# A hybrid decoder trunk on one core: w_in's column pairs in another order, and RWKV's side work moved along the program

## What was changed

The pairs of w_in after the convolution's come in the order lora columns, keys, values, receptances. The products of the decay gates and the a gates (12 of 18) and the sums of squares of the keys are issued beside pairs 23 and 24; the squares are taken of the keys on ScalarE with the gain as scale. The last pair (receptances) is token-shifted for the samples at once and for the prompt later. The key factor is made on ScalarE (`kf`). The splits of attention and convolution outputs, the receptances' decay, and the bonus product move into the five-level loop; the bonus sums move into the group norm. w_out's loads wait for the third state transition.

```diff
-        for lo, hi, shift in ((0, 6, 0), (6, 15, 10), (15, 16, 0), (16, 25, -10)):
+        for lo, hi, shift in ((0, 6, 0), (6, 15, 10), (15, 16, 0), (16, 22, -7), (22, 25, -16)):
...
     def sp_out(sp):
+        sp.wait_ge(S("transitions_out"), 3)
...
-            23: [lambda: pe_collect_values(pe, 0), lambda: pe_sample_values(pe, 1)],
-            24: [lambda: pe_collect_values(pe, 1), lambda: pe_sample_values(pe, 2)],
+            23: [lambda: pe_collect_values(pe, 0), lambda: pe_sample_values(pe, 1), lambda: pe_key_sums(pe),
+                 lambda: pe_gate(pe, (0, 1))],
+            24: [lambda: pe_gate(pe, (8, 9, 10, 11))],
...
                 products(pe, xH, xL, CK * k, CK, 2 * (i % 2), k == 0, k == 3, IN, IN_PER, i, k)
+                if i == 24 and k < 3:
+                    pe_gate(pe, (2 * k + 2, 2 * k + 3))
...
+    def dve_gates(dve):
+        v = nc.vector
+        dve_last_samples(dve)
         for j in range(RT):
+            dve.wait_ge(S("gates_out"), 2 * j + 1)
             v.tensor_tensor_scan(lc[:, j, 0:T], rst[:], sw[:, j, 0:T], 0.0, ALU.mult, ALU.add
                                  ).then_inc(S("decay_logs"), 1)
+        dve.wait_ge(S("head_spread"), 1)
+        for j in range(RT):
+            v.scalar_tensor_tensor(kk[:, j, :], ps[:, SPREAD[j], 0:N], vec("kk", j), pkr[:, j, :], ALU.mult, ALU.mult
+                                   ).then_inc(S("kk_made"), 1)
...
+        dve.wait_ge(S("key_terms"), 2 * RT)
+        link(v.tensor_tensor(pkr[:, :, T:N], pkr[:, :, T:N], kf[:, :, T:N], ALU.mult), dve)
...
+        v.tensor_tensor(bk[:, :, :, C:3 * C], pairs(bT), pairs(gr), ALU.mult).then_inc(S("decayed"), 1)
...
     def dve_inverse(dve):
...
         dve_level(dve, 0)
+        dve_keys(dve)
+        dve.wait_ge(S("grams_made"), 2)
         dve_gram(dve, 2, Aq[0], SL, 4)
+        dve_grown_keys(dve)
...
+        dve_last_tokens(dve)
+        dve_reads(dve)
         for lv in range(LEVELS):
...
             if lv == 0:
+                dve_split_attention(dve)
+                dve_sample_out(dve)
+                dve_split_conv(dve)
...
+            if lv == 2:
+                dve_bonus(dve)
+                dve_split_samples(dve)
...
         pe_group_sums(pe, 0)
...
+        pe_bonus(pe, 0)
         pe_group_squares(pe, 0)
         pe_group_sums(pe, 1)
         pe_group_spread(pe, 0)
+        pe_bonus(pe, 1)
```

More of the change, by code:

```diff
@@ L202, in build @@
     G = RT * N * 4
-    PR = PB + 12 * N * 4
-    aT = at("aT", [P, RT, N], F32, PB)
+    F0 = PB + 32 * N * 4
+    L0 = F0 + G
+    aT = at("aT", [P, RT, N], F32, M0 + 27456)
     bT = at("bT", [P, RT, N], F32, PB + G)
-    F0 = PB + 32 * N * 4
-    gg = at("gg", [P, RT, N], F32, F0)
+    ksq = at("ksq", [P, RT, N], F32, PB + G)
+    gg = at("gg", [P, RT, N], F32, M0 + 21120)
     bv = at("bv", [P, RT, N], F32, M0 + 33792)
[L209 to L215, removed]
+    sw = at("sw", [P, RT, N], F32, L0)
+    aa = at("aa", [P, RT, N], F32, L0 + G)
+    kk = at("kk", [P, RT, N], F32, L0 + 2 * G)
+    lc = at("lc", [P, RT, N], F32, L0 + 3 * G)
+    kf = at("kf", [P, RT, N], F32, 0)
+    rd = at("rd", [P, RT, N], F32, G)
+    gr = at("gr", [P, RT, N], F32, M0 + 10560)
     lora = at("lora", [P, 2, RW], F32, M0 + 4224)
-    dif = at("dif", [P, 2, N], F32, E0 + 5344)
+    dif = at("dif", [P, 2, N], F32, E0 + 6144)
+    dif24 = at("dif24", [P, 2, N], F32, E0 + 12544)
     rst = at("rst", [P, T], F32, E0 + 12544)
-    hd = at("hd", [P, 22], F32, E0 + 14624)
-    hs = at("hs", [H, RW], F32, M0 + 21120)
+    hd = at("hd", [P, 22], F32, E0 + 14656)
+    hs0 = at("hs0", [H, RW], F32, A0 + 29696)
+    hs = at("hs", [H, RW], F32, M0 + 5760)
     hn = at("hn", [H, N], F32, E0 + 13568)
+    pvs = at("pvs", [P, 4, NB], F32, E0 + 8256)
+    picked = at("picked", [P, 96], F32, E0 + 7712)
+    omk = at("omk", [P, RT], F32, K0 + 5248)
     S1 = at("S1", [96, C, C], F32, 16384)
@@ L242, in build @@
     Zq = Wq = [zz[:, n * H:n * H + H, :] for n in range(2)]
-    FQ_AT, TOKA_AT = (1, 2), (9, 10)
+    FQ_AT, TOKA_AT = (3, 4), (1, 2)
     Aak = Fq = inner_slots(*FQ_AT)
     toka = inner_slots(*TOKA_AT)
[L246 to L250, removed]
+    Xq = [m.rearrange("p (i t) c -> p i t c", t=2) for m in inner_slots(7, 8)]
+    Aq = inner_slots(0, 6)
+    Qq = inner_slots(9, 10)
+    UV = [early[:, 0:H, :], early[:, H:2 * H, :]] + inner_slots(5) + [last_uv[:]]
+    AR_AT, KB_AT = (7, 0, 3, 4), (8, 10, 6, 9)
     AR, KB = inner_slots(*AR_AT), inner_slots(*KB_AT)
-    states = [inner[:, k:k + RT, :] for k in (9 * H, 9 * H + RT, 10 * H)] + [ST[:]]
+    states = [inner[:, k:k + RT, :] for k in (H, H + RT, 2 * H)] + [ST[:]]
     lr = at("lr", [P, 2, RT, 2 * C], F32, PB)
@@ L507, in act_in @@
             21: [lambda: act_sample_exp(act)],
-            23: [lambda: act_load_values(act, (3, 4, 5)), lambda: act_sample_values(act, 0)],
-            24: [lambda: act_load_values(act, (6, 7)), lambda: act_sample_values(act, 1)],
+            22: [lambda: act_bend(act)],
+            23: [lambda: act_load_values(act, (3, 4, 5)), lambda: act_sample_values(act, 0),
+                 lambda: act_key_squares(act)],
+            24: [lambda: act_load_values(act, (6, 7)), lambda: act_sample_values(act, 1),
+                 lambda: act_key_root(act), lambda: act_gate(act, range(10))],
         }
@@ L924, in dve_conv_in, with dve_conv_taps @@
         v.tensor_copy(zo[:, 2:10, :].rearrange("p c r -> p r c"), pc[:, :, T:N]).then_inc(S("conv_state"), 1)
-    def dve_conv_taps(dve):
-        for i in (2, 1, 0):
+    def dve_conv_taps(dve, taps):
+        for i in taps:
             back = 2 - i
@@ L949, in dve_conv_samples, with mu, keep_shift, mix @@
         v.tensor_tensor(pu, pu, pb, ALU.mult).then_inc(S("conv_made"), 1)
+    def mu(j):
+        return vcol[:, 0, VA["mu"] + j:VA["mu"] + j + 1]
+    def keep_shift(dve, q):
+        j, s = 2 * column_pair(q) - 12, seat(q)
+        nc.vector.tensor_copy(shc[:].rearrange("p (c r) -> p r c", r=20)[:, j:j + 2, :], pj[:, s:s + 2, T - 1:N]
+                              ).then_inc(S("shift_columns"), 1)
+    def mix(dve, q, d, cols):
+        v, j, s = nc.vector, 2 * column_pair(q) - 12, seat(q)
+        for i in range(2):
+            v.scalar_tensor_tensor(pj[:, s + i, cols], d[:, i, cols], mu(j + i), pj[:, s + i, cols], ALU.mult, ALU.add
+                                   ).then_inc(S("mixed"), 1)
     def dve_token_shift(dve, steps):
         v = nc.vector
-        if steps[0] == 15:
-            dve.wait_ge(S("values_used"), 1)
         for q in steps:
-            j = 2 * column_pair(q) - 12
-            x = px[:, j:j + 2]
+            j, s = 2 * column_pair(q) - 12, seat(q)
+            x = pj[:, s:s + 2]
             dve.wait_ge(S("projected"), q + 1)
@@ L969, in dve_token_shift, with dve_last_samples, dve_last_tokens @@
             dve.wait_ge(S("shift_columns"), q - 14)
-            for i in range(2):
-                v.scalar_tensor_tensor(x[:, i, :], dif[:, i, :], vcol[:, 0, VA["mu"] + j + i:VA["mu"] + j + i + 1],
-                                       x[:, i, :], ALU.mult, ALU.add).then_inc(S("mixed"), 1)
+            mix(dve, q, dif, slice(0, N))
+    def dve_last_samples(dve):
+        q = MT // 2 - 1
+        j, s = 2 * column_pair(q) - 12, seat(q)
+        dve.wait_ge(S("projected"), q + 1)
+        dve.wait_ge(S("mixed"), 2 * (q - 15))
+        keep_shift(dve, q)
+        link(nc.vector.tensor_tensor(dif[:, :, T:N], shT[:, j:j + 2, :], pj[:, s:s + 2, T:N], ALU.subtract), dve)
+        dve.wait_ge(S("shift_columns"), q - 14)
+        mix(dve, q, dif, slice(T, N))
+    def dve_last_tokens(dve):
+        v, q = nc.vector, MT // 2 - 1
+        s = seat(q)
+        x = pj[:, s:s + 2]
+        dve.wait_ge(S("head_spread"), 1)
+        dve.wait_ge(S("decay_logs"), 6)
+        linked([
+            v.tensor_tensor(dif24[:, :, 1:T], x[:, :, 0:T - 1], x[:, :, 1:T], ALU.subtract),
+            v.tensor_scalar(dif24[:, :, 0:1], x[:, :, 0:1], -1.0, None, ALU.mult),
+        ], dve)
+        mix(dve, q, dif24, slice(0, T))
     def dve_split_conv(dve):
         v = nc.vector
-        dve.wait_ge(S("sample_kv_out"), 16 * 8)
+        dve.wait_ge(S("grams_made"), 6)
         dve.wait_ge(S("conv_head"), 1)
-        dve.wait_ge(S("conv_made"), 1)
         v.tensor_tensor(mixL[:, 10:16, :], pu, mixH[:, 10:16, :].bitcast(F32), ALU.subtract
@@ L1159, in act_sample_exp, with act_keep_picked, act_split_samples @@
                                  ).then_inc(S("sample_exp"), 1)
+    def act_keep_picked(act):
+        act.wait_ge(S("values_collected"), 3)
+        act.wait_ge(S("mixed"), 20)
+        nc.scalar.activation(picked[:, 0:32], ps[:, 5, 0:32], ACT.Copy).then_inc(S("values_out"), 1)
+        nc.scalar.activation(picked[:, 32:96], ps[:, 5, 64:128], ACT.Copy).then_inc(S("values_out"), 1)
     def act_split_attention(act):
-        act.wait_ge(S("values_collected"), 3)
         nc.scalar.activation(mixH[:, 0:4, 0:T], pq[:, :, 0:T], ACT.Copy).then_inc(S("attention_head"), 1)
```

(264 more changed lines are left out.)

184 lines of the change are left out of this document (95 added, 89 removed).

## What the kernel has to compute

```python
p = rms_norm(x) @ w_in              # [attn q,k,v | rwkv r,k,v,w,a,g | conv u,B,C]
xm = p_rwkv + (prev - p_rwkv) * mu  # token shift
decay = exp(-exp(-softplus(-(w0 + tanh(wl) @ w2)) - 0.5))
a = sigmoid(a0 + al @ a2);  g = sigmoid(gl) @ g2
kk = kr * k_k;  kk = kk / max(sqrt(sum(kk * kk)), 1e-12)    # per head
kmod = kr * (1 + (a - 1) * k_a)
y, wkv_new = wkv7_scan(wkv0, r, decay, kmod, v, -kk, kk * a)
y = (y - mean(y)) * rsqrt(var(y) + eps) * ln_w + ln_b       # per head
bonus = sum(r * kmod * r_k) * v
y_rwkv = (y + bonus) * g
mix = concat([o_att, y_rwkv, y_conv]) @ w_out
```

## The kernel as it stood

| what | value |
|---|---|
| median of 3 runs | 2160.91 us (2160.15 to 2162.11) |
| the profiled execution's own time, its span | 2158.34 us, 2156.6 us |
| TensorE busy | 2087.8 us (97%) |
| VectorE, ScalarE, GpSimd busy | 1175.5, 876.1, 198.3 us |
| chain that ended last | PE 91%, DVE 5%, ACT 1%, DMA 1% |

### Profiler output for the unedited kernel

How to read it: one execution, slowest core, us unless ns; L and a number is a source line. 1 busy time by engine, 2 the same in 40 slices (tenths; PEclk the granted TensorE clock), 3 DMA queues, 4 the chain that set the end, 5 groups by cost and what they waited for, 6 DMA issues and landing times.

```text
span 2156.6 us, 44699 instructions
## 1 busy us (share of the span) xinstructions
PE 2087.8 (97%) x18380; PEld 2048.8 (95%) x18380; DVE 1175.5 (55%) x1204; ACT 876.1 (41%) x984; POOL 198.3 (9%) x176
## 2 busy tenths in 40 slices
PE   6999999999999999999997979999999999999997
PEld 5999999999999999999984879999999999999997
DVE  5555555555444545669886455555555555544442
ACT  4444444444434444434325434444444444433432
POOL 3000000000000000023403830000000000000000
PEclk9999999999999999999997989999999999999998
DMA  5555555655555556577961035555555555555652
GB/s 161 181 180 183 179 183 178 182 182 179 178 184 175 178 182 192 167 214 218 282 207 39 9 105 185 177 184 180 180 183 178 183 179 181 182 174 181 195 175 90
DMA packets 359389, 373.36 MB, mean 173 GB/s; under 512 B 13397, under 2 KB 351865, under 8 KB 359206
## 3 DMA queue, kind: packets, MB, share of 16 engines
q1 hardware_dynamic: 349280, 348.17, 51.4%
q0 software_dynamic: 6288, 17.51, 3.2%
q10 hardware_dynamic: 3742, 6.52, 0.9%
HBM read 366.86 MB, written 5.32 MB: 173 GB/s over the span
## 4 chain that ended last, share of the span: by engine, by line
PE 91%; DVE 5%; ACT 1%; DMA 1%; issue 1%; ACTq 0%; POOL 0%; POOLq 0%; SPq 0%; DVEq 0%
PE ps L317 29%; PE ps L319 29%; PE ps L318 28%; DVE wL L304 2%; DMA raw<-in_w_in_dram 1%; PE ps L1444 1%; DVE xL L351 0%; PE ps L1691 0%; PE ps L1694 0%; PE ps L1702 0%; PE ps L1084 0%; DMA vrowa<-in_rwkv_mu_dram 0%; PE ps L1733 0%; PE ps L1718 0%; PE ps L1435 0%
## 5 line engine op out<-in xcount | busy, mean ns | idle before, releaser
L304 DVE TENSOR_TENSOR wL<-raw,wH 128x1024 fp32r<-128x1024 f32 (+1 forms) x676 | 828.5, 1232 | 858.0 <-ACT wH L298 857.6
L298 ACT ACTIVATE wH<-raw 128x1024 fp32r<-128x1024 f32 (+1 forms) x676 | 699.9, 1038 | 1000.0 <-PE ps L319 937.3
L317 PE MATMUL ps<-xH,wH 128*128 128x264 f32 x3616 | 1030.5, 285 | 10.7 <-DVE wL L304 10.6
L319 PE MATMUL ps<-xH,wL 128*128 128x264 f32 x3616 | 1028.4, 284 | 0.0
L318 PE MATMUL ps<-xL,wH 128*128 128x264 f32 x3616 | 1028.4, 284 | 0.0
L317 PEld LDWEIGHTS ps<-xH,wH 128*128 128x128 f32 x3616 | 682.4, 189 | 14.5 <-issue 12.7
L319 PEld LDWEIGHTS ps<-xH,wL 128*128 128x128 f32 x3616 | 682.3, 189 | 0.0
L318 PEld LDWEIGHTS ps<-xL,wH 128*128 128x128 f32 x3616 | 681.6, 188 | 0.2
L317 PE MATMUL ps<-hH,wH 128*128 128x264 f32 x1408 | 402.4, 286 | 0.0
L319 PE MATMUL ps<-hH,wL 128*128 128x264 f32 x1408 | 401.5, 285 | 0.0
L318 PE MATMUL ps<-hL,wH 128*128 128x264 f32 x1408 | 401.3, 285 | 0.0
(11 more groups left out here) (359 smaller groups left out, 1102.2 us busy)
## 6 DMA issues: line engine op xcount, KB each, us to landing
raw<-in_ffn_w_gate_dram SPq DMA_DIRECT2D x176, 512.0 KB, 3.5
raw<-in_ffn_w_up_dram SPq DMA_DIRECT2D x176, 512.0 KB, 3.5
raw<-in_ffn_w_down_dram SPq DMA_DIRECT2D x128, 512.0 KB, 3.6
raw<-in_w_in_dram SPq DMA_DIRECT2D x100, 512.0 KB, 5.0
raw<-in_ffn_w_down_dram SPq DMA_DIRECT2D x64, 384.0 KB, 3.0
raw<-in_w_out_dram SPq DMA_DIRECT2D x32, 512.0 KB, 3.9
kb<-in_cache_swa_k_dram POOLq DMA_DIRECT2D x24, 256.0 KB, 6.5
vb<-in_cache_swa_v_dram ACTq DMA_DIRECT2D x24, 256.0 KB, 6.2
```

Source lines behind the costliest of these rows:

```text
L298: nc.scalar.activation(wH[:, k % RING, 0:nk, :], raw[:, k % RING, 0:nk, :], ACT.Copy).then_inc(S("head_made"), 1)
L304: nc.vector.tensor_tensor(wL[:, k % RING, 0:nk, :], raw[:, k % RING, 0:nk, :], wH[:, k % RING, 0:nk, :].bitcast(F32), ALU.subtract).then_i ...
L317: nc.tensor.matmul(out, wH[:, k % RING, q, cols], high, start=a, stop=False)
L319: last = nc.tensor.matmul(out, wL[:, k % RING, q, cols], high, start=False, stop=b)
```

## Expected

TensorE was taken to bound the kernel while weights stream, the change acting in the stretch where none do. Terms 7.5 - 29.6 + 1 + 2.5 = -18.6 us gave 2143 us, range 2134 to 2153.

## Timing with the edit

The edit cost 1.1% of the run time.

The changed kernel took 2185.43 us (median of 4 runs, 2183.23 to 2187.53) against 2160.95 us for the kernel before. The ratio is 1.0113, with a 95% interval from 1.0095 to 1.013: slower by 24.5 us, where 2143 us was forecast. The profiled execution took 2187.53 us, its span is 2185.8 us.

What follows compares the result with a forecast made beforehand.

Steps and rivals of the forecast that it cites:

- The step that failed: Five-level loop: VectorE idle over half the time, so moved splits, decay and bonus hidden but for 1 us.
- The prediction's own case of a slower kernel: Gates hold up w_in, some 13 us of moved VectorE work falls on the path: about 2168 us; slower, chance 0.06.
- The waits it feared: Beside w_in's last pairs: ScalarE answers the gates late, about 0.9 us in each of 12 steps.
- it shouldn't take over the end: GpSimd's sample states: they start earlier too, so GpSimd should not set the end; no size given.
- GpSimd starts earlier: Sample states: GpSimd begins them earlier than before, given as why it shouldn't take over the end; no size.
- The work put into w_in: Inside w_in's stream: key sums and 24 gate instructions return at half the price, at full clock, plus 7.5 us.
- The preparation behind w_in: From w_in's end to the inverse: a chain mostly on VectorE, 30.5 us instead of 60.1, minus 29.6.
- The term for the group norm: At the end: bonus sums add one VectorE pass and a later ScalarE pass, plus 2.5 us.

Runs made afterwards that it cites:

- GpSimd started later: Against the changed kernel: bonus products moved before the level loop, GpSimd's sample-state passes start only when they are made; 2173.49 us, ratio 1.0056.

## Afterwards

### Why the prediction was wrong

The main cause of the loss is that VectorE stood still for GpSimd. The change moved six bonus products, the last differences and other passes with two operands in SBUF from a place where GpSimd was idle into the five-level loop, where GpSimd makes its 4.5 and 8.9 us passes over the sample states. There six products took 20.96 us and not 2.5, and two differences 10.0 us and not 0.85. The loop grew from 27.6 to 57.4 us. With GpSimd's passes cut short and VectorE's passes and their order kept, the loop took 27.5 us again and the kernel 2156.41 us, where the kernel before took 2162.93 and the changed one had been 1.13% above it.

The step that failed: "The loop of levels leaves VectorE idle over half the time, so I take the moved splits, decay and bonus as hidden but for 1 us." The idle time was about there: VectorE was idle for 12.6 of the loop's 27.5 us before (a little under half, not over it). The moved work is some 9 us, VectorE's busy time in the loop being 24.1 us with GpSimd's passes cut short and 14.9 before, and it fitted without lengthening the loop. Six reductions added to the kernel before, in the same level, left it at 2160.75 us. What isn't there is time in which a pass with two operands in SBUF may run beside GpSimd: six products of the same length in that place brought the kernel before to 2174.09 us. The loop grew by 29.8 us where 1 was forecast, so this term was mis-sized by about 29 us, and alone turns the sign. The Trainium skill states this rule in "SBUF — State Buffer", sections "Who interferes with whom" and "Summary: rules for kernel authors": a VectorE instruction with two SBUF inputs contends with a GpSimd instruction that reads SBUF, and the second to issue blocks until the first finishes. The traces agree: in the kernel before with the six products added, two of them took 4.65 and 8.92 us beside GpSimd passes of 4.59 and 8.98.

The prediction's own case of a slower kernel, about 2168 us, let some 13 us of moved VectorE work fall on the path and 10.8 us of waits for ScalarE beside the last pairs; by these terms it comes to 2166. It still priced the moved work at its own length, and so it too lies far below 2185. The waits it feared were 1.2 us.

The warning stood in the trace of the kernel before. There VectorE's split of a weight chunk, about 1.2 us elsewhere, took 3.62 us beside a GpSimd product, on these two lines:

```profile
1043.08 3.62 DVE L304 TENSOR_TENSOR wL<-raw,wH 128x1024 fp32r<-128x1024 f32 x1
```

```profile
1042.14 3.48 POOL L1309 TENSOR_TENSOR kb<-kb,qb 128x1536 f32<-128x1536 f32 x1 [4.42 <-DMA kb<-in_cache_swa_k_dram]
```

And the loop of the kernel before had only VectorE passes with one operand in SBUF: predicated copies from PSUM, a product with a mask, and reductions. The prediction looked at GpSimd's passes only for whether they would end in time ("it shouldn't take over the end"). They didn't take over the end, but the reason given, that GpSimd starts earlier, was wrong: its first long pass began at 1182.17 and not at 1177.83. In the kernel before that pass was over (1186.73) when the loop began; after, 6.0 of its 8.9 us lay in the loop.

The work put into w_in, forecast as 7.5 us, moved w_in's end by 14.0. The products themselves are about as sized: pair 23's sample products begin 6.5 us late (1104.05 against 1097.52), and the other 7.5 us come after that, with the key sums (2.83 us) and the gates. The 6.5 us were missing from the sum. Of them, 4.3 us are a longer stall of TensorE (5.27 against 1.02 us), during which VectorE did convolution passes while rounded weights waited. The granted clock was 0.87 from 1085 to 1090 us and 0.72 from 1090 to 1100, against 1.00 in the kernel before; the products of pair 22 began 0.22 us apart there and not 0.12, until 1095.5. With the convolution's sample part back in its place the stall was 0.73 us and w_in ended 3.6 us earlier, though the median of that kernel, 2186.14 us, was no lower: the interval of its ratio is 9 us wide and can't show 3.

The preparation behind w_in was forecast at 30.5 us instead of 60.1; it took 43.6, a gain of 16.5 where 29.6 was claimed. The direction was right. The sum had counted one engine's list, VectorE's. The chain ran elsewhere: TensorE's spread of norms and last sample values up to 1154, then copies, 4.83 us of gate products for g and a 1.28 us table load stood ahead of the first exponential at 1163.7, and VectorE waited 8.7 us for it. This is read from the trace alone; no run tried another order.

The term for the group norm, plus 2.5 us, measured plus 1.5, if all that the stretch from the loop's end to w_out gained is put down to it. That w_out's loads start later isn't seen: the last step of the chain ahead of w_out's first product is VectorE's split of a chunk (1.17 us), as before, and no DMA.

### What to carry to other kernels

Idle time of VectorE beside a busy GpSimd isn't free for every pass: ask of each moved pass how many of its operands lie in SBUF (and beware of tensor-scalar passes, one of which was held with a single one), and look at the length of GpSimd's passes there, since the price is what is left of that pass, and of each that follows it without a gap, and not the work's own length. Look for one slow copy of an otherwise constant instruction (max against median of a line) in the trace of before: it shows the hold, and with whom. If the order of two engines is changed to avoid it, list all passes that could fall into the hold, or it only moves; and for a moved chain, add up the engine lists that feed it, not the one that does most of the work.

### What the runs showed of the hardware that was not expected

- A held VectorE instruction is shown as running: 8.92 us for a product that takes 0.5, and 51.84 us "busy" in a stretch of 57.5 that had about 24 us of work (the busy time less the 27.6 us that the held passes lost; with GpSimd's passes cut short the same work showed 24.12 us busy).
- Not only passes with two operands in SBUF were held: a tensor-scalar pass over two elements a partition took 4.41 us beside a GpSimd pass, and 0.17 with that pass cut short.
- The hold costs little the other way: where a held VectorE pass came in just ahead of it, GpSimd's halving took 4.78 us (the changed kernel) and 5.32 (GpSimd started later), against 4.55 in the kernel before.
